# Head decays of a two-direction SSD mixer: an added mask and one exp per head with a bias on ScalarE, and the cross-chunk part from cross scores instead of a state

## What was changed

Each unit now has a buffer of its own (`unit[u]`, 128 x 1024, both directions). The columns that hold the sums at each row hold `log(dt) - sum` instead, so `dt` goes into the exponent. For a unit:

- the DMA (`load_f`) is issued by ScalarE for all units, for the next group, after `diag` of the same unit;
- VectorE adds a mask (0 or -1e30) to the 128 x 1024 of both directions (`mask`);
- ScalarE takes eight exps of 128 x 128, one for each head and direction, with the head's column as bias (`decay`);
- VectorE adds the two directions and multiplies by the scores (`weigh_scores`, two instructions of 128 x 512); GpSimd no longer takes part.

TensorE's `score` makes the scores of each chunk's B with C of both chunks (two products of 256 columns); ScalarE copies all 512 columns out. `off(g, t)` multiplies the cross scores by the weighed `xs` and takes the place of `carried`; `state`, the transposes of B, `btok`, `state_out` and the masks on `gt` are gone. VectorE scales and adds the result with two instructions of 128 x 512 (`add_off`), after unit 3 instead of before unit 2. The two memsets of the convolution's pads in each group are gone, too.

The core of the diff:

```diff
-        fbc = [area_d[:, i * 8 * P:(i + 1) * 8 * P].rearrange("p (d h l) -> p d h l", d=2, h=4) for i in range(2)]
+        spare = [sb(f"spare{i}", [P, 8 * P]) for i in range(2)]
+        unit = [a_.rearrange("p (d h l) -> p d h l", d=2, h=4)
+                for a_ in (area_d[:, 0:8 * P], spare[0][:], area_c[:, 0:8 * P], spare[1][:])]
...
+        scores = sb("scores", [P, TT, TT, P])
+        cols = sb("cols", [P, 4, P])
...
@@ TensorE: score, off
                 for t in range(TT):
-                    pe.matmul(sbk[0][:, rows(t)], cur[:, 0, rows(t)], cur[:, 1, rows(t)], start=True, stop=True)
-                for t in range(TT):
-                    mm = pe.transpose(sbk[1][:, rows(t)], cur[:, 0, rows(t)], ident[:])
+                    mm = pe.matmul(sbk[1][:, t * T:(t + 1) * T], cur[:, 0, rows(t)], cur[:, 1, :], start=True, stop=True)
                 mm.then_inc(sc_done, 1)
...
-            def state(g, t):
+            def off(g, t):
 
                 if t == 0:
-                    pe.wait_ge(btok_done, (g + 1).n)
+                    pe.wait_ge(sc_out, (g + 1).n)
                 else:
-                    pe.wait_ge(gy_off, (g.times(16) + 8).n)
+                    pe.wait_ge(off_scaled, (g.times(2) + 1).n)
                 pe.wait_ge(xw_done, (g.times(2) + (t + 1)).n)
-                pe.matmul(sbk[1][:], btok[:, t, :], xw[:], start=True, stop=True).then_inc(st_done, 1)
-            def carried(g, t):
-                pe.wait_ge(st_out, (g.times(2) + (t + 1)).n)
-                pe.matmul(sbk[1][:], cur[:, 1, rows(1 - t)], st[:, t, :], start=True, stop=True).then_inc(off_done, 1)
+                pe.matmul(sbk[1][:], scores[:, t, 1 - t, :], xw[:, t, :], start=True, stop=True).then_inc(off_done, 1)
...
@@ ScalarE: decay, next_f, chain
             def decay(g, u):
-                act.wait_ge(e_min, (g.times(4) + (u + 1)).n)
-                act.activation(e1[:], e1[:], ACT.Exp).then_inc(e_exp, 1)
-            def state_out(g, t):
-                act.wait_ge(st_done, (g.times(2) + (t + 1)).n)
-                act.copy(st[:, t, :], sbk[1][:]).then_inc(st_out, 1)
+                t, hh = u // 2, u % 2
+                act.wait_ge(e_masked, (g.times(4) + (u + 1)).n)
+                for d in range(2):
+                    for h in range(4):
+                        ex = act.activation(unit[u][:, d, h, :], unit[u][:, d, h, :], ACT.Exp,
+                                            bias=cols[:, t, bass.ds(g.times(HPG).n + d * NH + 4 * hh + h, 1)])
+                    ex.then_inc(e_exp, 1)
+            def next_f(g, units):
+                if g.loop is None and g.base == NG - 1:
+                    return
+                for u in units:
+                    act.wait_ge(yd_done, (g.times(4) + (u + 1)).n)
+                    load_f(act, g + 1, u)
...
-                    load_f(act, g, 1)
                     act.wait_ge(sc_done, (g + 1).n)
-                    act.copy(btok[:].rearrange("p t n -> p (t n)"), sbk[1][:, 0:T]).then_inc(btok_done, 1)
+                    wait(act, off_done, g.times(2))
+                    wait(act, m_done, g.times(4))
+                    act.copy(scores[:].rearrange("p t j n -> p (t j n)"), sbk[1][:]).then_inc(sc_out, 1)
                     decay(g, 0)
-                    load_f(act, g, 2)
                 elif k == 2:
+                    decay(g, 1)
                     act.wait_ge(back_tr, (g + 1).n)
                     wait(act, yd_done, g.times(4))
                     wait(act, xw_done, g.times(2))
...
-                    decay(g, 1)
-                    load_f(act, g, 3)
                     split_hi(z_end + 4)
                     split_hi(z_end + 5)
                     out_of_psum(zq, 1, z_end, zs[:, 1, :], ACT.Copy)
-                    state_out(g, 0)
                 elif k == 4:
                     decay(g, 2)
                 elif k == 5:
-                    state_out(g, 1)
                     decay(g, 3)
                     for t in range(TT):
                         act.wait_ge(acc_free[zq.slot(2)][t], (zq.half() + 1).n)
                     act.activation(zs[:], zs[:], ACT.Silu).then_inc(z_silu, 1)
                     act.activation(warm[:], eps[:], ACT.Sqrt)
+                    next_f(g, (0, 1))
+                elif k == 6:
+                    next_f(g, (2,))
                 elif k == 7:
+                    next_f(g, (3,))
...
+            act.wait_ge(col_done, 1)
             act.wait_ge(f_saved, 16)
+            for u in range(4):
+                load_f(act, Pos(0), u)
...
@@ VectorE: mask, weigh_scores, add_off
+            def mask(g, u):
+                dve.wait_ge(f_in[u], (g + 1).times(32).n)
+                dve.tensor_tensor(unit[u], unit[u], masks[:].unsqueeze(2).to_broadcast([P, 2, 4, P]),
+                                  ALU.add).then_inc(e_masked, 1)
+            def weigh_scores(g, u):
+                t, n = u // 2, g.times(4) + (u + 1)
+                dve.wait_ge(e_exp, n.times(2).n)
+                dve.tensor_tensor(unit[u][:, 0], unit[u][:, 0], unit[u][:, 1], ALU.add).then_inc(m_part, 1)
+                dve.wait_ge(sc_out, (g + 1).n)
+                dve.wait_ge(m_part, n.n)
+                dve.tensor_tensor(unit[u][:, 0], unit[u][:, 0], scores[:, t, t, :].unsqueeze(1).to_broadcast([P, 4, P]),
+                                  ALU.mult).then_inc(m_done, 1)
+            def add_off(g, t):
 
                 o = 1 - t
                 dve.wait_ge(off_done, (g.times(2) + (t + 1)).n)
-                for h in range(HPG):
-                    cs = slice(h * HD, (h + 1) * HD)
-                    ef = cols[:, 5, bass.ds(g.times(HPG).n + t * NH + h, 1)]
-                    dve.scalar_tensor_tensor(gy[:, o, cs], sbk[1][:, cs], ef, gy[:, o, cs],
-                                             ALU.mult, ALU.add).then_inc(gy_off, 1)
+                ef = cols[:, 3, bass.ds(g.times(HPG).n + t * NH, HPG)].unsqueeze(2).to_broadcast([P, HPG, HD])
+                dve.tensor_tensor(offw.rearrange("p (h c) -> p h c", h=HPG),
+                                  sbk[1][:].rearrange("p (h c) -> p h c", h=HPG), ef, ALU.mult).then_inc(off_scaled, 1)
+                dve.wait_ge(off_scaled, (g.times(2) + (t + 1)).n)
+                dve.wait_ge(gy_skip, (g.times(2) + (o + 1)).n)
+                dve.tensor_tensor(gy[:, o, :], gy[:, o, :], offw, ALU.add).then_inc(gy_off, 1)
...
-                    decays(g, 2)
+                    weigh_scores(g, 2)
                     dve.wait_ge(yd_done, (g.times(4) + 2).n)
-                    dve.wait_ge(gy_skip, (g.times(2) + 2).n)
+                    dve.wait_ge(gy_skip, (g.times(2) + 1).n)
                     dve.tensor_tensor(gy[:, 0, :], gy[:, 0, :], sbk[0][:], ALU.add).then_inc(gy_yd, 1)
-                    add_carried(g, 0)
-                    decayed(g, 2)
                 elif k == 5:
-                    decays(g, 3)
-                    decayed(g, 3)
+                    weigh_scores(g, 3)
+                    add_off(g, 0)
                 elif k == 6:
                     dve.wait_ge(yd_done, (g.times(4) + 4).n)
-                    dve.wait_ge(gy_off, (g.times(16) + 8).n)
...
                 chain(g, 0)
-                chain(g, 1)
+                mask(g, 0)
+                mask(g, 1)
                 split_lo(s + 8)
                 split_lo(s + 9)
-                decayed(g, 0)
-                decays(g, 1)
+                weigh_scores(g, 0)
                 split_lo(s + 10)
                 split_lo(s + 11)
-                decayed(g, 1)
+                mask(g, 2)
+                weigh_scores(g, 1)
+                mask(g, 3)
                 split_lo(s + 12)
                 split_lo(s + 13)
 
...
@@ VectorE: dt_steps, once
-                dve.wait_ge(dt_act, 7)
+                dve.wait_ge(dt_act, 4)
+                dve.wait_ge(f_ready, 4)
+                dve.tensor_tensor(dtw[:, 1, :], dtw[:, 1, :], dtw[:, 3, :], ALU.subtract).then_inc(dt_vec, 1)
+                dve.wait_ge(dt_act, 8)
...
@@ GpSimd: head_group
             def head_group(g):
-                wait(pool, off_done, g.times(2))
+                wait(pool, sc_done, g)
                 for m in range(2):
                     src = area_a[:, bass.ds(g.times(T).n + m * (NG * T), T)]
                     if m == 1:
                         pool.tensor_copy(cur[:, m, :], src).then_inc(cur_done, 1)
                     else:
                         pool.tensor_copy(cur[:, m, :], src).then_inc(cur_half, 1)
-                wait(pool, e_sub, g.times(8) + -2)
-                load_f(pool, g, 0)
-                weigh_scores(g, 0)
                 weigh(g, 0)
-                skip(g)
-                weigh_scores(g, 1)
                 weigh(g, 1)
-                weigh_scores(g, 2)
-                weigh_scores(g, 3)
+                skip(g, 0)
+                skip(g, 1)
...
-    masks = np.stack([s <= l, s >= l], axis=1).astype(np.float32)
```

(1 more changed line is left out.)

131 lines of the change are left out of this document (42 added, 89 removed).

## The computation

```
xdt = x * dt
a_cs = cumsum(dt * A)                              # within a chunk
decay[l, s] = exp(a_cs[l] - a_cs[s]) for s <= l, else 0
scores = C B^T                                     # per group and chunk, 128 x 128
y_diag = (scores * decay) @ xdt
states = (B * exp(a_cs[end] - a_cs))^T @ xdt       # per chunk
y_off  = (C @ state of the chunk before) * exp(a_cs)
y = y_fwd + y_bwd + x * D
```

## Where the time went without the edit

| | |
|---|---|
| three runs | 2348.3, 2349.72, 2350.84 us |
| span of the profiled execution, first to last instruction | 2347.3 us |
| its device time | not given apart; one of the three runs above, so 1.0 to 3.5 us lie around the span |
| TensorE, matmuls | busy 2233.2 us, 95% |
| TensorE, weight loads | busy 1824.1 us, 78% (beside the matmuls) |
| VectorE (DVE) | busy 1484.1 us, 63% |
| ScalarE (ACT) | busy 1087.4 us, 46% |
| GpSimd (POOL) | busy 353.2 us, 15% |
| memory traffic | 425.06 MB, 181 GB/s |

### One profiled run, no edit

How to read it: one execution, slowest core, us unless ns; L and a number is a source line. 1 busy time by engine, 2 the same in 40 slices (tenths; PEclk the granted TensorE clock), 3 DMA queues, 4 the chain that set the end, 5 groups by cost and what they waited for, 6 DMA issues and landing times.

```text
span 2347.3 us, 30109 instructions
## 1 busy us (share of the span) xinstructions
PE 2233.2 (95%) x10036; PEld 1824.1 (78%) x10036; DVE 1484.1 (63%) x1776; ACT 1087.4 (46%) x1297; POOL 353.2 (15%) x233
## 2 busy tenths in 40 slices
PE   7998889889889899999999999998999999999998
PEld 5877668668668678888888888876888888888886
DVE  5778986886986975445445455478445445445446
ACT  3565445444544444434435435434444444444443
POOL 2005550550550530000000000035000000000001
PEclk7999999999999999999999999999999999999999
DMA  6455546546446565555555565554656455555453
GB/s 204 144 196 174 159 134 210 156 131 215 148 137 215 194 209 198 187 189 186 189 197 179 187 207 179 179 176 151 211 180 213 174 185 201 175 190 198 173 192 124
DMA packets 234759, 425.06 MB, mean 181 GB/s; under 512 B 13489, under 2 KB 40273, under 8 KB 233153
## 3 DMA queue, kind: packets, MB, share of 16 engines
q1 hardware_dynamic: 206176, 395.43, 49.9%
q10 hardware_dynamic: 25344, 12.59, 2.2%
q0 software_dynamic: 3168, 16.19, 2.0%
HBM read 421.92 MB, written 2.23 MB: 181 GB/s over the span
## 4 chain that ended last, share of the span: by engine, by line
PE 78%; DVE 15%; issue 3%; ACT 2%; DMA 1%; DVEq 1%; POOL 0%; SPq 0%; ACTq 0%
PE acc L318 24%; PE acc L320 24%; PE acc L319 24%; DVE wlo L960 6%; DVE area_c L1055 2%; DVE area_b L1030 1%; PE tb L418 1%; DVE area_c L1058 1%; DVE area_c L1065 1%; PE sbk L458 1%; ACT area_c L696 1%; DVE area_b L1074 1%; PE sbk L468 1%; DMA raw<-in_in_proj 0%; PE tb L427 0%
## 5 line engine op out<-in xcount | busy, mean ns | idle before, releaser
L960 DVE TENSOR_TENSOR wlo<-raw,whi 128x1024 fp32r<-128x1024 f32 x746 | 945.3, 1315 | 407.1 <-ACT whi L646 399.8
L646 ACT CAST whi<-raw 128x1024 fp32r<-128x1024 f32 x746 | 765.3, 1053 | 559.7 <-PE acc L320 393.7
L318 PE MATMUL acc<-whi,xTl 128*128 128x512 f32 x1696 | 680.3, 401 | 11.7 <-DVE wlo L960 10.8
L320 PE MATMUL acc<-wlo,xTh 128*128 128x512 f32 x1696 | 663.2, 391 | 0.0
L319 PE MATMUL acc<-whi,xTh 128*128 128x512 f32 x1696 | 662.8, 391 | 0.0
L318 PE MATMUL acc<-whi,hTl 128*128 128x512 f32 x1280 | 513.6, 401 | 7.1 <-DVE wlo L960 4.7
L320 PE MATMUL acc<-wlo,hTh 128*128 128x512 f32 x1280 | 500.5, 391 | 0.0
L319 PE MATMUL acc<-whi,hTh 128*128 128x512 f32 x1280 | 500.2, 391 | 0.0
L318 PEld LDWEIGHTS acc<-whi,xTl 128*128 128x128 f32 x1696 | 320.8, 189 | 86.1 <-DVE wlo L960 15.6
L319 PEld LDWEIGHTS acc<-whi,xTh 128*128 128x128 f32 x1696 | 321.0, 189 | 68.8 <-issue 4.9
L320 PEld LDWEIGHTS acc<-wlo,xTh 128*128 128x128 f32 x1696 | 320.0, 189 | 68.4
(11 more groups left out here) (154 smaller groups left out, 1214.1 us busy)
## 6 DMA issues: line engine op xcount, KB each, us to landing
raw<-in_w SPq DMA_DIRECT2D x512, 512.0 KB, 4.8
raw<-in_in_proj SPq DMA_DIRECT2D x162, 512.0 KB, 4.8
raw<-in_out_proj SPq DMA_DIRECT2D x64, 512.0 KB, 4.7
area_d<-f_scratch ACTq DMA_DIRECT2D x48, 256.0 KB, 4.6
area_d<-f_scratch POOLq DMA_DIRECT2D x16, 256.0 KB, 6.2
area_a<-in_ln_g POOLq DMA_DIRECT2D x4, 1024.0 KB, 4.9
area_a<-in_ln_b POOLq DMA_DIRECT2D x4, 1024.0 KB, 7.4
raw<-in_pool_w SPq DMA_DIRECT2D x8, 512.0 KB, 4.7
```

The costliest lines, as they stand in the source:

```text
L318: pe.matmul(dst, lhs[1][:, kt, rows(t)], hi, start=first and i == 0, stop=False)
L320: mm = pe.matmul(dst, lhs[0][:, kt, rows(t)], lo, start=False, stop=end)
L646: act.copy(whi[:, s.slot(RING)], raw[:, r]).then_inc(hi_ready, 1)
L960: dve.tensor_tensor(wlo[:, slot], raw[:, r], whi[:, slot].bitcast(F32), ALU.subtract).then_inc(lo_ready, 1)
```

## Forecast, written ahead of the run

TensorE, busy 95%, bounds the kernel, losing time in the SSD groups to late VectorE and a lowered clock. 4 + 13 + 28 + 21 + 22 - 2 - 3.5 = 82.5 us saved gives 2267 us, range 2245 to 2300.

## On the chip

Faster: a run takes 3.9% less time than it did.

The changed kernel takes **2257.83 us** (median of 4 runs, 2257.06 to 2259.89), the kernel before beside it 2349.12 us (2348.3 to 2350.84): a ratio of 0.9613, 95% interval 0.960 to 0.9627. The forecast was 2267, the range 2245 to 2300. The profiled execution after took 2259.89 us, 2 more than the median, with a span of 2257.7.

What follows compares the result with a forecast made beforehand.

Steps and rivals of the forecast that it cites:

- Exps: ScalarE's 128-column exps: 0.30 us each, eight in 2.5 us; bounds 0.2 and 0.4; rival of 0.40 or more, chance 0.08.
- The rule on table loads: Rival on ScalarE's table switches: each drains 1.38 us, delaying exps before `xs`; sum 11 us smaller, 2278 us, chance 0.02.
- `wlo`: TensorE's waits for `wlo` before large products: slabs split earlier without waiting for GpSimd, so all 13 us go.
- Clock, state products and `score`: On TensorE: 21 us from no clock fall behind unit 2, 22 us from removed state products, 2 us added by `score`.
- Wait before unit 0: TensorE's wait before unit 0's diagonal products: 0.5 us saved per group, 4 in all; ScalarE becomes the late engine.
- C: End of the convolution in a group, 481.6 us in group 4, the landmark from which the prediction counted its steps.
- Wait before unit 2: TensorE's wait there falls from 5.1 to about 1.8 us, 24 in 7 groups; ScalarE behind the weights' ring late next.
- Group 0: Eight DMA issues on ScalarE directly before the copy into the convolution: 3.5 us added on the path.
- a pair of groups in 154 to 157 us: Sign in the profile after: a pair of SSD groups takes this long instead of 177 us.
- the clock still falls: Rival: TensorE's wait before unit 2 stays over 2.3 us, the clock's 21 us stay lost: 2288 us, chance 0.14.
- slower: Rival: ScalarE waits for TensorE's units 2 and 3 with slab casts queued behind; 95 us lost, 2362 us, chance 0.05.
- More is gained: Rival: exps cost 0.2 us, unit 2's wait vanishes, unit 0's shrinks by 1 us per group: 2247 us, chance 0.12.

Runs made afterwards that it cites:

- experiment 3: Changed kernel with one exp of 128x1024 per unit and no bias in place of eight of 128x128: 2254.8 us, ratio 0.9596.
- Experiment 2: Kernel before without GpSimd's weighing of the scores for the decays, a constant in their place: 2304.15 us, ratio 0.9803.
- Experiment 10: Changed kernel with group 0's eight sum loads issued on GpSimd and VectorE's mask of unit 3 moved behind the addition to `gy`: 2261.88 us, ratio 0.9626.
- experiment 9: Changed kernel with group 0's eight sum loads issued on GpSimd, the four for units 2 and 3 only behind the silu: 2251.31 us, ratio 0.9585.
- experiment 8: Changed kernel with group 0's eight sum loads issued on GpSimd instead of ScalarE: 2255.65 us, ratio 0.9602; the changed kernel repeated beside it: 2259.16 us.
- experiment 1: Kernel before with four float32 products of 128x512 filling TensorE's idle time ahead of unit 2's diagonal products: 2350.55 us, ratio 1.0003.

## Review

### Why the prediction was right, and which steps were not

The direction and the mechanism were right in the main, and 2257.8 lies 9 us under the forecast, inside the forecast's own range of 2256 to 2275. That it came so near is in part luck: the steps below missed by 13 us on one side and 6 on the other. Step by step:

- **Exps**: forecast 0.30 us apiece and 2.5 for eight; 2.45 measured. Nearly all of them beside TensorE as said (experiment 3).
- **The rule on table loads** (the Trainium skill, ScalarE: Activation LUTs, What ACT_TABLE_LOAD costs: a drain of some 1.38 us with each switch): the trace after disagrees again, the first exp starts 0.01 us behind the load.
- **`wlo`**: forecast 13, 13.0 measured. Experiment 2 shows that it hung on GpSimd's work.
- **Clock, state products and `score`**: forecast 43 together less 2 for `score`, 43.3 us less of TensorE's busy time measured, at a granted clock of 1.00. No run measures the clock's share and the products' share apart.
- **Wait before unit 0**: forecast 4 us for 8 groups ("the late engine here becomes ScalarE"); the whole wait went in every group, 2.32 us in group 4 and 8.1 in all. The exps do stand where I put them: C is 438.43, the copy of `xs` starts at 446.09, C + 7.7, and the step had C + 8.2. But C itself came 2 us sooner against TensorE's clock: from the transposes for the convolution to C it is 12.2 us after (426.19 to 438.43) and 14.2 before (467.42 to 481.64). Before, ScalarE's copy into the convolution stood behind a cast that waited 1.29 us for a slab, and slabs' buffers were given back late by the same slow `wlo`. I had held C fixed. That link is read from the timelines; no experiment isolates it.
- **Wait before unit 2**: the size was off (1.8 us forecast, 0.9 to 1.0 in even and 0.2 to 0.3 in odd groups, 29 us gained instead of 24) and the step named the wrong engine. "The second can only start when TensorE has used the slab 8 before it": the trace shows the cast at 452.25 waiting only for its DMA, since the slab 8 before belonged to the z block, whose products end by 447.6; I had counted the ring off by one block. The engine that is late is VectorE, with mask 3 slowed beside GpSimd (2.06 us, 1.22 at best) and four slabs ahead of the sum. Experiment 10 (mask moved, 0.4 us of wait left) says so. Experiment 3 adds that VectorE's being late hangs a little on ScalarE after all, through the 0.82 us for which it waits for unit 0's exps.
- **Group 0**: forecast 3.5 us for eight issues at 0.44 to 0.47; measured 11.1 us of issuing, and a start of the groups that is 8.3 us later. The price per issue was taken from pairs, and eight in a row don't go at it.

The misses: +10.5 on the diagonal waits (42.5 against 32), +2.3 on clock, products and `score` (43.3 against 41), -4.8 on group 0, -1 behind the stage: +7 in all, the 7 us by which the span's gain of 89.6 exceeds the 82.5. Of the prediction's signs, a pair of groups in 154 to 157 us did not come: it is 150.4.

What the sum hid is that its terms don't stand alone. I gave 22 us to the state products and 21 to the clock, each as if it could be had by itself. The runs say 4 to 7.5 us for the whole cross-chunk part alone and nothing for the filling that raised the clock. The waits that came in their place say why: VectorE and ScalarE were late already. The terms added up because the new decays relieved these engines in the same change. Of the rivals, "the clock still falls" and "slower" did not come: the granted clock is 1.00 in the middle of the stage, and no cast of ScalarE is among the releasers of TensorE's longer waits. "More is gained" came in part, though not by cheaper exps.

### What to carry to other kernels

When the profile shows an engine that waits for a late one, a saving on the waiting engine (fewer matmuls, a better clock) can be worth little or nothing until the late engine has been relieved, as here (none of the clock's 21 us, 4 to 7.5 of the products' 22); first price what shortens the late engine's queue ahead of the wait, and count the rest only on top of it. Hold no landmark fixed: here the convolution's end itself moved by 2 us, since buffers came free sooner. And a step that is harmless in the steady loop can be the largest loss in the first iteration, where its DMA issues and transfers stand uncovered beside the weights: spread them over queues and over time, as the 6.5 us from after to experiment 9 show.

### What was unexpected of the hardware

- **Issues in a row**: eight broadcast loads of 256 KB issued on ScalarE's queue took 0.99, 1.08, 5.02 and 4.03 us a pair; behind four casts 0.99, 1.08, 1.77 and 2.48. On GpSimd eight in a row took 1.5 us a pair throughout (experiment 8). Why the later ones are slow on ScalarE's queue no run isolates.
- **The clock**: in experiment 1 the granted clock fell behind 1.64 us of idle after the filling products in groups 2 and 4 and not in group 6; in the kernel before it did not fall behind 2.32 us of idle after large products. The length of the idle time is not the whole of it.
- **GpSimd beside VectorE**: an operation of VectorE with two SBUF inputs of 128x1024 took 2.06 us beside GpSimd's products and 1.22 without, one of 128x512 1.53 and 0.68. GpSimd's own products of that time ran at 1.8 us apiece (29.5 us for 16).
